# Weights and parameters laid out by the host in slot order, six weight units of half the size, the output matrix in pieces, and the state-space constants spread over the first feed-forward

## What was changed

The host lays every weight out so that a load reads one run of 8 KB per partition (6 KB for the unit `m`). The three slots become six units of 4 KB per partition, and each load has the wait of the unit six places before it. GpSimd issues the loads of the next stage ahead of the layer norms. `WOUT` is loaded in 11 pieces, one ahead of each of the loads of units 6 to 16. The parameters of the state space arrive in four plain DMAs. Its constants use scratch in the region of `X` (which is loaded again afterwards) instead of that of `WOUT`; their VectorE operations are handed out by a budget per step of the first feed-forward, and their TensorE and ScalarE parts are put one per step at steps 22 to 29 and 34 to 41. The first four units of a feed-forward are used for the first 512 tokens, then for the second 512; the mixer's first projection goes likewise.

```diff
-    WS = [view(OFF["R3"] + 8 * KBY * i, BF16, [4096]) for i in range(3)]
+    WS = [view(OFF["R3"] + 4 * KBY * i, BF16, [2048]) for i in range(6)]
-    PN = view(R2o, F32, [16, 2, 128])
-    TMASK = view(R2o + 40 * KBY, F32, [512])
+    TMASK = view(OFF["GB"] + 6 * KBY, F32, [512])
+    PN = view(OFF["X"], F32, [16, 2, 128])
...
+    SLOT = {n: i % 6 for i, n in enumerate(UNITS)}
+    BEFORE = {n: UNITS[i - 6] for i, n in enumerate(UNITS) if i >= 6}
+    FF = [(f, 0) for f in range(FIRST)] + [(f, 1) for f in range(FIRST)]
+    FF += [(f, th) for f in range(FIRST, NF) for th in range(2)]
...
+            for n, (f, th) in enumerate(FF):
...
+                if q == 0 and n in PT_AT:
+                    s5_pt(n - PT_AT[0])
+                if q == 0 and n in TOEP_AT:
+                    s5_toep(n - TOEP_AT[0])
...
-                            for ci in range(4):
-                                if k == WCH[ci][0]:
-                                    pe.wait_ge(*S.at("wout%d" % ci, q))
+                            if k % 2 == 0:
+                                pe.wait_ge(*S.at("wout%d" % (k // 2), q))
...
+    PT_AT = range(22, 30)
+    TOEP_AT = range(34, 42)
...
+                budget = 10
+                while budget > 0 or n == PT_AT[0] - 1 and ("pro", "pn") not in S.new:
+                    cost = next(setup, None)
+                    if cost is None:
+                        break
+                    budget -= cost
...
-                    ln(L, s, PSALL[:, 512 * b0:512 * b0 + 1024], 2 * ALPHA, [("mm", "out", L, s)])
+                    ln(L, s, PSALL[:, 512 * b0:512 * b0 + 1024], 2 * ALPHA, [("mm", "out", L, s)] + ([("xr%d" % s, 0)] if L == 0 else []))
...
+        def load(*name):
+            if name in BEFORE:
+                pool.wait_ge(*S.at(*unit_free(BEFORE[name])))
+            n = 1536 if name[0] == "m" else 2048
+            pool.dma_start(out=WS[SLOT[name]][:, 0:n], in_=SRC[name[0]](*name[1:])).then_inc(
+                *S.up("w%d" % SLOT[name], *name, by=16))
...
+        def ffn_in(q):
+            for f in range(6, NF):
+                if f - 6 < 11:
+                    load_out(q, f - 6)
+                load("f", q, f)
...
         for m in range(2):
-            ffn(2 * m, 4 * m)
+            ffn_in(2 * m)
+            for ct in range(4):
+                load("cch", m, ct)
+            load("su", m, 0)
+            load("su", m, 1)
             mixer(m)
-            ffn(2 * m + 1, 4 * m + 2)
-            ple(m)
+            for f in range(6):
+                load("f", 2 * m + 1, f)
+            for s in range(8):
+                ln(4 * m + 1, s)
+            ffn_in(2 * m + 1)
+            for i in range(4):
+                load("pg", m, i)
+            load("pi", m, 0)
+            if m == 0:
+                load("f", 2, 0)
+            for s in range(8):
+                ln(4 * m + 2, s)
+            for s in range(8):
+                if m == 0 and s == 6:
+                    for f in range(1, 6):
+                        load("f", 2, f)
+                ln(4 * m + 3, s)
...
-        params()
-        sp.wait_ge(*S.at("qb"))
+        sp.dma_start(out=GBs[:, 0:4, :, :].rearrange("p a b c -> p (a b c)"), in_=bc_d).then_inc(*S.up("prm", by=16))
+        sp.dma_start(out=DSK, in_=dsk_d).then_inc(*S.up("prm", by=16))
+        sp.dma_start(out=CW.rearrange("p a b -> p (a b)"), in_=cw_d).then_inc(*S.up("prm", by=16))
+        sp.wait_ge(*S.at("pro", "qb1"))
...
                 sp.wait_ge(*S.at("toep", 7))
+                for s in range(8):
+                    load_x(s, "xr", 0)
```

More of the change, by code:

```diff
@@ L74, in write_program @@
     p_d = din("p", (SEQ, PLE))
[L75 to L78, removed]
+    wi_d = [din("ffn%d_w_in" % i, (NF, 128, 2048)) for i in (1, 2)]
+    wo_d = [din("ffn%d_w_out" % i, (128, NF * D)) for i in (1, 2)]
     lng_d = [din("ln%d_g" % i, (1, D)) for i in range(1, 5)]
     lnb_d = [din("ln%d_b" % i, (1, D)) for i in range(1, 5)]
[L81 to L96, removed]
+    cch_d = din("mix_w_cch", (4, 128, 2048))
+    wsu_d = din("mix_w_su", (2, 128, 2048))
+    wcb_d = din("mix_w_cb", (2, 128, 2048))
+    wg_d = din("mix_w_g", (8, 128, 2048))
+    wm_d = din("mix_w_m", (8, 128, 1536))
+    mwo_d = din("mix_w_out", (128, 8 * D))
+    pwg_d = din("ple_w_gate", (4, 128, 2048))
+    pwi_d = din("ple_w_in", (128, 2048))
+    sm_d = din("ssm_sm", (128, 48))
+    bc_d = din("ssm_bc", (128, 1024))
+    dsk_d = din("ssm_d", (128, 32))
+    cw_d = din("conv_wb", (128, 16))
     out_d = nc.dram_tensor("out", [SEQ, D], F32, kind="ExternalOutput").ap()
@@ L151, in write_program @@
     HALFPI = misc(F32, [1])
-    SM = misc(F32, [22, 16])
+    SM = misc(F32, [3, 16])
+    ST2 = misc(F32, [12, 16])
+    ZP = misc(F32, [2, 16])
+    WP = misc(F32, [2, 16])
+    IP = misc(F32, [2, 16])
+    CT1 = misc(F32, [2, 16, 8])
+    CT2 = misc(F32, [2, 16, 8])
     PW16 = misc(F32, [2, 16, 16])
@@ new lines, in write_program @@
+    for m_ in range(2):
+        UNITS += [("f", 2 * m_, f) for f in range(NF)]
+        UNITS += [("cch", m_, ct) for ct in range(4)] + [("su", m_, 0), ("su", m_, 1), ("cb", m_, 0), ("cb", m_, 1)]
+        for ft_ in range(8):
+            UNITS += [("g", m_, ft_), ("m", m_, ft_)]
+        UNITS += [("f", 2 * m_ + 1, f) for f in range(NF)]
+        UNITS += [("pg", m_, i) for i in range(4)] + [("pi", m_, 0)]
+    SLOT = {n: i % 6 for i, n in enumerate(UNITS)}
+    BEFORE = {n: UNITS[i - 6] for i, n in enumerate(UNITS) if i >= 6}
@@ L238, in pe_program, with unit @@
+    def unit(name, shape):
+        w = WS[SLOT[name]]
+        if len(shape) == 2:
+            return w[:, 0:shape[0] * shape[1]].rearrange("p (k c) -> p k c", k=shape[0])
+        return w.rearrange("p (k h c) -> p k h c", k=shape[0], h=shape[1])
     def pe_program():
@@ L271, in ffn_in @@
         def ffn_in(q):
[L272 to L295, removed]
@@ new lines, in ffn_in @@
+            L = IN_LN[q]
+            for n, (f, th) in enumerate(FF):
+                hs = slice(th * 512, (th + 1) * 512)
+                w = unit(("f", q, f), (8, 2, 128))
+                if th == 0:
+                    pe.wait_ge(*S.at("w%d" % SLOT["f", q, f], "f", q, f))
+                if f == 0:
+                    for s in range(4 * th, 4 * th + 4):
+                        pe.wait_ge(*S.at(*XTEV(L, s, 0)))
+                        pe.wait_ge(*S.at(*XTEV(L, s, 1)))
+                ba = bank("A", ("silu", q, f, th))
+                bb = bank("A", ("h", q, f, th))
+                for k in range(8):
+                    i = pe.matmul(PS[ba][:], lhsT=w[:, k, 0, :], rhs=XT[:, k, hs], start=k == 0, stop=k == 7)
+                i.then_inc(*S.up("mm", "in", q, f, th, "gate"))
+                for k in range(8):
+                    i = pe.matmul(PS[bb][:], lhsT=w[:, k, 1, :], rhs=XT[:, k, hs], start=k == 0, stop=k == 7)
+                i.then_inc(*S.up("mm", "in", q, f, th, "up"))
+                if q == 0 and n in PT_AT:
+                    s5_pt(n - PT_AT[0])
+                if q == 0 and n in TOEP_AT:
+                    s5_toep(n - TOEP_AT[0])
@@ L315, in ffn_out, with s5_pt @@
             transposes(X, L, 7)
[L317 to L335, removed]
+        def s5_pt(bk):
+            if bk == 0:
+                pe.wait_ge(*S.at("pro", "pn"))
+            b = bank("B", ("pt", 2 * bk + 1))
+            for gpl in range(2):
+                for ri in range(2):
+                    c0 = (gpl * 2 + ri) * 128
+                    i = pe.transpose(PS[b][:, c0:c0 + 128], PN[:, 2 * bk + gpl, ri, :], IDF)
+            i.then_inc(*S.up("mm", "pt", bk))
@@ L337, in mixer, with s5_toep @@
+        def s5_toep(bk):
+            if bk == 0:
+                pe.wait_ge(*S.at("pps", 3))
+                pe.wait_ge(*S.at("qt", 3))
+            b = bank("B", ("tmask", bk))
+            for gl in range(4):
+                g = 4 * bk + gl
+                i = pe.matmul(PS[b][:, gl * 128:(gl + 1) * 128], lhsT=PPS[:, g, :], rhs=QT[:, g, :],
+                              start=True, stop=True)
+            i.then_inc(*S.up("mm", "toep", bk))
         def mixer(m):
             L = 4 * m
[L339 to L348, removed]
+            for th in range(2):
+                hs = slice(th * 512, (th + 1) * 512)
+                for s in range(4 * th, 4 * th + 4):
+                    pe.wait_ge(*S.at(*XTEV(L, s, 0)))
+                    pe.wait_ge(*S.at(*XTEV(L, s, 1)))
+                for ct in range(4):
+                    w = unit(("cch", m, ct), (8, 2, 128))
+                    if th == 0:
+                        pe.wait_ge(*S.at("w%d" % SLOT["cch", m, ct], "cch", m, ct))
@@ L478, in ple @@
                     for k in range(8):
-                        i = pe.matmul(PS[bg][:], lhsT=XT[:, k, s * 128:(s + 1) * 128], rhs=W8[sl][:, k, :],
+                        i = pe.matmul(PS[bg][:], lhsT=XT[:, k, s * 128:(s + 1) * 128], rhs=wg[k // 4][:, k % 4, :],
                                       start=k == 0, stop=k == 7)
@@ L552, in ffn_in @@
```

(187 more changed lines are left out.)

454 lines of the change are left out of this document (118 added, 336 removed).

## The program it belongs to

```python
x = layer_norm(ALPHA*x + 0.5*swiglu(x, ffn1_w_in, ffn1_w_out))      # d 1024, d_ff 2816
mix = token_mixer(x, ...)
x = layer_norm(ALPHA*x + mix)
x = layer_norm(ALPHA*x + 0.5*swiglu(x, ffn2_w_in, ffn2_w_out))
e = (p @ ple_w_in) * sigmoid(x @ ple_w_gate)
x = layer_norm(ALPHA*x + e)

def swiglu(x, w_in, w_out):
    gate, up = split(x @ w_in, 2); return (silu(gate)*up) @ w_out
def token_mixer(h, ...):
    cb, cc, ch, su, g_conv, g_ssm = split(h @ w_in)
    y_conv = (cb * causal_conv3(cc*ch)) @ conv_w_out
    s = gelu(s5_scan(su, ...))          # diagonal complex state space, 32 groups of 16, 64 states
    ga, gb = split(s @ w_glu)
    return (sigmoid(g_conv)*y_conv + sigmoid(g_ssm)*ga*sigmoid(gb)) @ w_out
```

## The kernel as it stood

| what | value |
|---|---|
| time, median of 3 | 2262.73 us |
| profiled execution's own time, span of its trace (core 6) | 2254.32 us, 2253.2 us |
| TensorE busy, matmul | 1534.0 us (68%) |
| VectorE, ScalarE, GpSimd busy | 705.3, 546.4, 473.6 us |
| first half, second half of the tokens, by the trace | about 0 to 1213 us, 1213 to 2253 us |
| input matmuls of q = 0, with loading x, to the first output matmul | 0 to 364.85 us |
| input matmuls of q = 2, with loading x, to the first output matmul | 1213 to 1403.28 us |
| DMA packets, moved, mean rate | 288170, 135.14 MB, 60 GB/s |
| of them under 512 B | 161344 |
| SyncE's parameter loads and x | 32.04 MB, 107136 packets |

### One profiled run, no edit

The page is one execution under the profiler, slowest core; times in us unless marked ns, Lnnn a source line. Parts: engine busy times, 40 slices in busy tenths (PEclk is TensorE's granted clock), DMA queues, the critical chain, the costliest instruction groups (busy, mean ns, idle before and its releaser), DMA issues.

```text
span 2253.2 us, 21606 instructions; the slowest of 8 cores (2206.2 to 2253.2 us)
## 1 busy us (share of the span) xinstructions
PE 1534.0 (68%) x7200; PEld 728.7 (32%) x7200; DVE 705.3 (31%) x1362; ACT 546.4 (24%) x901; POOL 473.6 (21%) x338
## 2 busy tenths in 40 slices
PE   4733287956049857999453799949209967899662
PEld 2311133423024423444222344423104433344320
DVE  1626231215734521212132121213763441111133
ACT  1200211312032421113263111321113251112245
POOL 1000001412002340104244010341002171102424
PEclk8866688978579979999676899979659988999876
DMA  8870462085017069600426953038105309730121
GB/s 133 59 43 1 73 114 29 1 126 54 0 29 72 1 97 140 79 13 1 84 86 128 163 63 38 1 52 112 17 19 50 33 15 167 98 48 1 50 63 47
DMA packets 288170, 135.14 MB, mean 60 GB/s; under 512 B 161344, under 2 KB 267840, under 8 KB 287808
## 3 DMA queue, kind: packets, MB, share of 16 engines
q0 software_dynamic: 180928, 101.72, 35.4%
q1 hardware_dynamic: 107136, 32.04, 7.3%
HBM read 222.87 MB, written 8.39 MB: 103 GB/s over the span
## 4 chain that ended last, share of the span: by engine, by line
PE 49%; DMA 13%; DVE 13%; SPq 8%; ACT 7%; issue 5%; POOL 3%; DVEq 0%; ACTq 0%; POOLq 0%
PE psall L308 12%; PE psall L287 10%; PE psall L291 9%; PE psall L435 9%; DMA arena<-ffn_w_in 9%; DVE arena L982 6%; SPq L1210 5%; DVE arena L686 2%; DMA arena<-ple_w_in 2%; SPq L1202 2%; POOL arena L1125 2%; DMA arena<-mix_w_in 2%; PE psall L268 1%; PE psall L352 1%; PE psall L356 1%
## 5 line engine op out<-in xcount | busy, mean ns | idle before, releaser
L287 PE MATMUL psall<-arena 128*128 128x512 bf16 x1408 | 352.4, 396 | 184.1 <-DVE arena L706 97.4
L291 PE MATMUL psall<-arena 128*128 128x512 bf16 x1408 | 337.2, 383 | 0.0
L308 PE MATMUL psall<-arena 128*128 128x512 bf16 x1408 | 310.8, 381 | 0.0
L1125 POOL TENSOR_TENSOR arena<-arena 128x1024 f32<-128x1024 f32 x64 | 150.2, 2346 | 656.7 <-ACT arena L549 656.0
L706 DVE TENSOR_TENSOR arena<-arena,psall 128x512 bf16<-128x512 f32 x176 | 120.9, 688 | 531.9 <-PE psall L291 531.9
L557 ACT ACTIVATE arena<-psall 128x512 f32<-128x512 f32 x176 | 104.9, 597 | 652.2 <-PE psall L287 642.5
L287 PEld LDWEIGHTS psall<-arena 128*128 128x128 bf16 x1408 | 140.1, 101 | 366.2 <-issue 214.2
L1105 POOL DMA_DIRECT2D arena<-ffn_w_in x88 | 77.6, 891 | 595.6 <-PE psall L291 561.0
L435 PE MATMUL psall<-arena 128*128 128x512 bf16 x896 | 195.1, 381 | 6.0 <-ACT arena L625 6.0
L291 PEld LDWEIGHTS psall<-arena 128*128 128x128 bf16 x1408 | 139.8, 99 | 172.8 <-issue 12.1
L308 PEld LDWEIGHTS psall<-arena 128*128 128x128 bf16 x1408 | 138.4, 98 | 162.6 <-issue 3.0
(11 more groups left out here) (115 smaller groups left out, 1249.0 us busy)
## 6 DMA issues: line engine op xcount, KB each, us to landing
arena<-ffn_w_in POOLq DMA_DIRECT2D x88, 512.0 KB, 11.7
arena<-ffn_w_out POOLq DMA_DIRECT2D x8, 1536.0 KB, 29.0
arena<-ffn_w_out POOLq DMA_DIRECT2D x8, 1280.0 KB, 41.8
arena<-x SPq DMA_DIRECT2D x16, 512.0 KB, 6.3
arena<-mix_w_in POOLq DMA_DIRECT2D x32, 256.0 KB, 4.9
out<-arena SPq DMA_DIRECT2D x16, 512.0 KB, 2.6
arena<-arena SPq DMA_DIRECT2D x16, 256.0 KB, 4.8
arena<-ln_g SPq DMA_DIRECT2D x8, 512.0 KB, 5.6
```

The lines of the kernel that those rows point to most:

```text
L287: i = pe.matmul(PS[ba][:], lhsT=w[:, k, fl * 128:(fl + 1) * 128], rhs=XT[:, k, hs], start=k == 0, stop=k == 7)
L291: i = pe.matmul(PS[bb][:], lhsT=w[:, k, 256 + fl * 128:256 + (fl + 1) * 128], rhs=XT[:, k, hs], start=k == 0, stop=k == 7)
L308: i = pe.matmul(PS[b0 + hf][:], lhsT=H[:, k, s * 128:(s + 1) * 128], rhs=WOUT[:, k, hf * 512:(hf + 1) * 512], start=k == 0, stop=k == NF - 1)
L1125: pool.tensor_tensor(xs, xs, GB[:, 0, :], ALU.mult).then_inc(*S.up("lng", L, s))
```

## Expected

The prediction took TensorE to bound the kernel wherever it is fed. Its terms, 2263 - 165 - 119 - 16 + 10, gave 1973, said as 1970 us, with 1925 to 2035 us in 8 of 10 cases.

## Timing with the edit

The edit saved 10.3% of the run time.

The changed kernel took 2032.21 us (median of 4 runs, 2026.81 to 2054.83) against 2263.4 us before; the ratio is 0.8974, 95% interval [0.8946, 0.9002]. In a later set of runs, on a chip that the record numbers 0, the same kernel took 1970.95 us against 2254.51 us: 0.8741 [0.8718, 0.8764]. Which chip the first runs had is not on record. One execution of each set, 2054.83 and 2211.89 us, had one die in a slower state and does not count in the ratios. The experiments go after the difference of 61 us.

What follows compares the result with a forecast made beforehand.

Steps and rivals of the forecast that it cites:

- The first feed-forward: Up to its output matmuls: 30 us to the first input matmul, 155 of matmuls, 15 for constants; 200 us, 165 less.
- The weights elsewhere: TensorE's waits for late weights behind the first feed-forward go, through earlier issue and interleaved pieces: 119 us less.
- restarts at the lower clock: Some eight restarts of TensorE at the lower clock vanish, about 2 us each: 16 us less.
- The new wait: Reloaded x and the first norm's gain and bias share queues with weights near the first output tiles: 10 us more.
- The step that failed in the first runs: Wherever TensorE is fed, its clock is 0.98, so a feed-forward's 704 input matmuls need about 155 us.
- The prediction's one way to end slower: Long rows through the casting queue at 64 GB/s: 270 us per feed-forward's weights, about 2430 us; chance of slower 0.02.

## Looking back

### Why the prediction was right in its sum, and 62 us off in the first runs

The main cause of the speed-up is that TensorE no longer waits for parameters, constants and weights. In the trace before, its input matmuls waited 97 us for VectorE, 83 us for the feed-forwards' weights, 36 us for the mixer's and 17 us for the embedding's; after, 2.6 us for VectorE and none for weights. (39.9 of the 83 us and all of the 36 stand in the profile as "issue", with no releaser named; that they are late weights is read from the chain, where, except at the very first matmul, a weight's transfer stands just before.) VectorE's 97 us are not its constants alone: in the longest of these waits, 53 us, it waits 47 us itself for the last of the small parameter loads. Removing all this takes the kernel from 2254.5 to 1971 us in runs in which TensorE keeps its full clock (0.8741). The forecast was 1970. That it is met within 1 us is partly luck: the gain was 284 us against 290 forecast, and the kernel before took 2254.5 us there, not 2263.

The parts are read from the following rows: the first input matmul, TensorE's wait at the first norm (in brackets), VectorE's wait for the parameters, and the window from the first output matmul to the end, whose second number is TensorE's busy time. Before:

```profile
31.14 3.57 PE L287 MATMUL psall<-arena 128*128 128x512 bf16 x8 [6.08 <-issue]
386.19 1.28 PE L268 MATMUL psall<-arena 128*128 128x128 f32 x8 [2.34 <-POOL arena L1127]
DVE arena L722 <- DMA arena<-conv_b: 47.4, 1, 47.4
365.00:2253.00 1888.00, 1347.10 (x6368) 640.53 (x6366) 574.30 (x1031) 498.88 (x823) 449.50 (x306) 0.85 0.40 58
```

After, in the later runs at full clock:

```profile
43.37 2.55 PE L277 MATMUL psall<-arena 128*128 128x512 bf16 x8
233.72 1.94 PE L260 MATMUL psall<-arena 128*128 128x128 f32 x8 [9.67 <-POOL arena L1035]
205.00:1970.00 1765.00, 1332.91 (x6369) 639.12 (x6366) 577.18 (x1031) 499.12 (x823) 381.61 (x282) 0.88 0.34 64
```

- **The first feed-forward: forecast 165 us, measured 160.** Its output matmuls start at 204.76 us instead of 364.85. I had put the first input matmul at 30 us and the constants' own TensorE work at 15. It starts at 43 us, 12 later than before: x now lands 23.2 us after its issue (median) instead of 10.9, while the first weights land after 20.1 instead of 33.4. With the plain parameter loads alone it is still 10.4, so they are not the cause; no run isolates more. It is a cost of the change that the sum did not have. The constants cost about 5 us of TensorE's time, and the two errors nearly cancel. Of the 160 us, the plain parameter loads alone gave 65 when put into the kernel before. Putting the last constants back in one lump cost 22 us. The remaining 73 were not isolated; with plain parameters alone, the trace still shows 25 us behind VectorE's long operations, 42 us in the lump and 12 us behind the output matrix.
- **The weights elsewhere: forecast 119 us and 16 us of restarts at the lower clock; measured 119 and 14.** The 119 us of waits for weights behind the first feed-forward are gone, and TensorE's busy time there falls from 1347.1 to 1332.9 us for the same matmuls. Issuing the next stage's loads ahead of the layer norms is worth 66 us: with that order undone, the kernel took 2037 us instead of 1971 on the same chip. Putting the output matrix between the weight units is worth 33 us: in one block, it took 2071 us with late issue and zeroed activations, where late issue alone took 2037 with real data (and 2038 with zeros on another chip). What is left was not isolated by a run.
- **The new wait: forecast 10 us, measured 5 to 7.** The first norm's parameters stand behind the reloaded x. TensorE waits 7.35 us there in the first runs and 9.67 in the later ones, against 2.34 in the kernel before. All waits other than for weights, behind the first feed-forward, together grow by 9.6 us.
- **The step that failed in the first runs: that TensorE, once fed, runs at a clock of 0.98.** I took this from stretches of the kernel before in which it did. In the changed kernel's first runs the clock fell to 0.81, in the second feed-forward's input stage for 162 us with TensorE busy in all of them. The slowest core spent 376 us there; at full clock that work takes 0.81 x 376 = 305 us, so 71 us went to the clock. By this estimate it would have ended without them at 2028 - 71 = 1957 us, much as its pair of cores did in other executions of the same runs (1959 to 1965 us at a mean clock of 0.89). In the later runs, with no such stretch, the cores took 1959 to 1970 us, and the second feed-forward's input stage 153 us instead of 178. The prediction had no term for this; that 2032 us still lies within its range, 3 us from the upper end, is luck.

What brings the 0.81 stays open. It is not real data in this schedule alone, since the later runs had both and no such stretch. It is not the stage alone: in the first runs the third feed-forward's input stage, the same work, ran at 0.99 on the same core. Nor is it a fixed core, since cores 6 and 7 had it in some executions and cores 0 to 3 were free of it in another. Whether the chip matters can't be told, since that of the first runs is not on record.

The Trainium skill's page "TensorE: Matmul & The Clock Gate", in Part 1, describes a peak-current limit that takes a whole die to 13/16 of the clock once three of its cores run dense matmuls, says that it depends on the data, and tells the reader to budget that clock for all-core work. The traces agree on the level (0.81), and on its coming with dense matmuls. They do not agree that it always comes: in the later runs all eight cores ran the same stages at 0.99. Nor does the whole die go together: in the first runs cores 6 and 7 lost the clock 240 us after their start and cores 4 and 5, on the same die, only after 317 us. That zeros avoid it could not be shown, since real data avoided it too on the chip where both ran.

The prediction's one way to end slower, long rows that go badly through the casting queue (64 GB/s), did not come: from 90 to 140 us all queues together moved 173 GB/s, of which the casting queue, by its packets, about 150. The 64 GB/s were not that queue's price either: in the window they were read from, half of the DMA share was SyncE's small parameter packets.

### What to carry to other kernels

Where the busiest engine waits at stage borders, look first at the program order of the engine that issues the loads: loads ahead of the norms gave 66 us without any faster transfer. Parameters that a core needs in a transposed order are cheap to lay out on the host and dear to transpose in small DMAs (65 us here). Two kernels are compared side by side on one chip, with their clock records: a tie of 2034 and 2032 us between runs made apart was a difference of 66 us on one chip.

### What the runs showed of the hardware that was not expected

- A granted clock of 0.81, apart from 1.0 and 0.5, in stretches of up to 162 us on core 6, in the first runs of the changed kernel alone and in none of the nine later profiles, one of which is of the changed kernel with real data. Different pairs of cores had it at different times (236 us in all on cores 0 to 3, 376 to 389 us on cores 4 to 7), and not in every execution.
- Longer rows sped the weight loads little. The casting queue's packets fell from 180928 to 27648. In a stretch full of loads all queues together then moved 173 GB/s at a DMA share of 1.05; in the kernel before it was 158 and 170 GB/s, at 1.11 and 1.15, in the stretches where the second and fourth feed-forward wait for weights:

```profile
810.00:882.00 72.00, 45.41 (x199) 20.32 (x197) 8.94 (x13) 9.04 (x14) 13.14 (x16) 0.81 1.11 158
1855.00:1923.00 68.00, 45.42 (x199) 20.36 (x199) 8.95 (x13) 9.04 (x14) 12.99 (x15) 0.83 1.15 170
...
90.00:140.00 50.00, 50.00 (x241) 23.76 (x240) 44.39 (x45) 10.01 (x20) 5.80 (x11) 1.00 1.05 173
```

The Trainium skill's page "DMA: Bandwidth & Descriptors", under Specifications, puts the least transfer for full rate at 512 bytes. The rows of the feed-forwards' input weights before (256 values) were written as 512 bytes in bf16, and the trace agrees that little was left to gain.
